# Last output-projection chunk in two token halves, with routing and gather of the first half inside the second

## The chip, the cores and the metric

One NeuronCore of a Trainium2 chip. The metric is the device time of one execution in microseconds (us). TensorE does matmuls, VectorE, ScalarE and GpSimd the elementwise work, and SyncE (SP) issues most of the DMA transfers. Each engine runs its own queue in order, and semaphores tie the queues together.

## The reference

One layer of an encoder: 256 tokens, model width D = 2048, fp32.

```
xn   = rms_norm(x)
zin  = xn @ w_in + b_in                      # hyena, spatial gating and two gates
y_hy = hyena_mixer(...); y_sg = spatial_gating(...)
merged = gate_hy * (y_hy @ w_hy_out) + gate_sg * (y_sg @ w_sg_out)
x = x + merged @ w_out                       # output projection
h = rms_norm(x)
p_grp = softmax(h @ w_rg + b_rg); grp = argmax(p_grp)        # 4 groups, top 1
le = (h @ w_re + b_re)[grp]; top_v, top_i = top_k(le, 2)      # 4 experts each, top 2
wts = p_grp[grp] * softmax(top_v)
x = x + sum over the two experts of wts * (silu(h @ w_gate) * (h @ w_up)) @ w_down
out = rms_norm(x)
```

## The kernel before

Every weight matrix is read in units of 256 rows by 512 columns (512 KB). SP loads a unit into a ring of raw slots. ScalarE copies it to a rounded high part `w_hi` and signals `hi_done`. VectorE subtracts to get the low part `w_lo` and signals `lo_done`. TensorE multiplies three products per 128 rows and per block of 128 tokens (high by high, high by low, low by high) and signals `unit_done`. `w_hi` and `w_lo` have four slots each (`SPLIT`), so a unit is split only when the unit four before it is finished on TensorE. SP, ScalarE and VectorE all walk the units in the same order. Further work is hung into that walk: `hooks[u]` runs after unit u on that engine.

The output projection has four chunks of 512 columns with eight units each (units 0 to 31 of the stage `E8`). For both token blocks together, a chunk c is followed by `residual(c)` on VectorE (the sum goes to `x2_tok`, then times the norm gain `g_ffn` to `wide`), `square(c)` on ScalarE, `h_transpose(c)` on TensorE, `h_evac(c)` on ScalarE and VectorE, and `router(c)` on TensorE (20 router columns). For chunks 0 to 2 these steps are hooked into the next chunk's units. For chunk 3 nothing follows to hook them into, and they stand one after another: transposes, copies and router, the inverse root mean square (a power on GpSimd), scaling of `wide`, logits, the choice of the group (`first_max`), prefix sums over the tokens by small matmuls, token positions, a one-hot permutation `perm` (`make_perm`), and a gather (matmuls with `wide` as stationary and `perm` as moving operand). The gather gives group 0's tokens as `mid_hi` and `mid_lo` (`gather_evac`). The choice of the experts and their weights runs on VectorE beside the gather. Then `comb_gather` gathers the weights.

The expert stage (`M8`) runs four groups of 96 units. For each expert there are eight gate units, eight up units and eight down units, with one token block of 128 slots (`CAP`). Its first four units are split at the end of the stage `E8` (units 32 to 35 there). A rule for groups of more than 128 tokens repeats the stage, decided by `rounds`.

Of the kernel before, what the change touches and what calls it, by code (L numbers as in the profile page):

```python
# [30 lines left out]
ALU = mybir.AluOpType  # L31
AX = mybir.AxisListType.X

P = 128
# [25 lines left out]

GATHER_AT, GATHER_BANK = [81, 84, 87, 90], [3, 0, 1, 3]
# [11 lines left out]
def build(nc, x, w_in, w_hy_out, w_sg_out, w_out, w_gate, w_up, w_down, b_in, filt_w3, hy_skip,  # L73
# [4 lines left out]
    with ctx:  # L78
# [6 lines left out]
        def region(name, words, *layouts):  # L85
# [83 lines left out]
            "conv_done", "dve_order", "f_arg", "f_mm", "f_sin", "filt_in", "filt_mm", "ga_hi", "ga_lo", "ga_mm",  # L169
# [6 lines left out]
            "ident_ready", "g_mix_in", "tables_in", "u_mm", "u_odd", "v_t", "var_ready", "vtok_ready",  # L176
# [179 lines left out]
        def _(act):  # L356
# [193 lines left out]
            def square(c):  # L550

                act.wait_ge(S["x_mid"], c + 1)
                for b in range(TB):
# [8 lines left out]

            hooks = {4: [lambda: m_evac(3, feat_hi[:, 6 * N:8 * N])]}
            for c in range(3):
                hooks[8 * c + 12] = [lambda c=c: square(c)]
                hooks[8 * c + 15] = [lambda c=c: h_evac(c)]

            hooks[34] = [lambda: square(3), lambda: h_evac(3)]
            splits(E8, 4, 36, hooks)

            act.wait_ge(S["rstd_ready"], 3)
            act.wait_ge(S["h_tr"], 4)
            for b in range(TB):
                nc.scalar.activation(wide_t[:, b], wide_t[:, b], ACT.Copy,
                                     scale=rstd[:, 2, b:b + 1]).then_inc(S["h_norm"], 1)

            act.wait_ge(S["r_mm"], 1)
            act.wait_ge(S["r_log"], 1)
            nc.scalar.activation(oh[:, 1], oh[:, 0], ACT.Exp).then_inc(S["r_exp"], 1)
            act.wait_ge(S["r_m12"], 1)  # L580
            nc.scalar.activation(stat[:, 16:18], stat[:, 14:16], ACT.Exp).then_inc(S["r_exp2"], 1)
# [11 lines left out]
            for q in range(4):  # L593
                gather_evac(0, q, 4 + q)
# [10 lines left out]
            def group(i8, i, first, last):  # L605
# [28 lines left out]
                hooks = {11: [lambda: silu(0)], 19: [perm_evac]}  # L634
                for e in range(1, PER):
# [30 lines left out]
            act.wait_ge(S["rstd_ready"], 4)  # L666
# [9 lines left out]
        def _(dve):  # L676
# [307 lines left out]
            for c in range(3):  # L984
                hooks[8 * c + 11] = [lambda c=c: residual(c)]
                hooks[8 * c + 15] = [lambda c=c: h_evac(c)]
            splits(E8, 4, 35, hooks)
            residual(3)
            h_evac(3)


            dve.wait_ge(S["sumsq2"], 4 * TB)
            link(V.tensor_reduce(stat[:, 4:6], stat[:, 48:56].rearrange("p (b c) -> p b c", b=TB), AX, ALU.add))
            mean_square(2, stat[:, 4:6])
            link(V.memset(posi[:, 8], -1.0))
            dve.wait_ge(S["rstd_ready"], 3)
            dve.wait_ge(S["r_mm"], 1)
            for b in range(TB):
                ins = V.scalar_tensor_tensor(logits[:, b], bank[:, 6 + b, 0:20], rstd[:, 2, b:b + 1], brt[:, b],
                                             ALU.mult, ALU.add)  # L1000
            link(ins)
# [17 lines left out]

            def make_perm(i):  # L1020
# [8 lines left out]
            first_max(G1, lg, mg)  # L1029
            dve.sem_inc(S["oh_ready"], 1)  # L1030
            link(V.tensor_tensor(oh[:, 0], lg, bc4(mg), ALU.subtract))
            dve.sem_inc(S["r_log"], 1)
            sel = lesel[:].rearrange("p b (g e) -> p b g e", g=GROUPS)
            for b in range(TB):
# [634 lines left out]
```

## Time and profile before

| what | value |
|---|---|
| median of 3 runs | 1281.73 us (1280.24 to 1282.8) |
| profiled execution, its own time | 1282.53 us |
| profiled execution, span from first to last instruction | 1280.6 us |
| TensorE busy | 97% of the span |
| VectorE busy | 75% |
| ScalarE busy | 58% |
| mean granted TensorE clock | 0.989 |

The profile is one execution. Busy time is that of records of instructions. A granted clock of 1.00 is 2.4 GHz, of 0.50 1.2 GHz. Matmul records overlap: a record lasts longer than the step from one to the next.

### The profile page before, as it was taken

To read this page: it belongs to the slowest core of one execution; us is meant where nothing else is said; L and a number is where in the kernel's file an instruction comes from. 1 tells how busy PE (TensorE), PEld (TensorE's weight loads), DVE (VectorE), ACT (ScalarE), POOL (GpSimd) and SP (SyncE) were. 2 spreads that over 40 slices of the span, in tenths; PEclk is the share of its full clock that TensorE was granted. 3 is DMA by queue.
4 is the path that set the end of the run, shared out by engine and by line. 5 is a ranking of instruction groups with operands and counts; after the bars stand their busy time and mean duration, and the time that the engine had idled before them with its cause. 6 is when DMAs were issued, how large, how long until landed. Compare 5 with 4: busy or idle time off the path is not lost.

```text
span 1280.6 us, 16842 instructions
## 1 busy us (share of the span) xinstructions
PE 1247.6 (97%) x5718; PEld 1023.5 (80%) x5718; DVE 966.2 (75%) x1036; ACT 746.0 (58%) x821; POOL 4.8 (0%) x9
## 2 busy tenths in 40 slices
PE   7999999999999999999998999999999999999994
PEld 5788888777877888888888888888888888888883
DVE  4657766667767855556555899799989999799986
ACT  4654444543343444444435877677767777677774
POOL 0000000000000000000000000000000000000000
PEclk9999999999999999999997999999999999999998
DMA  8586655644544566677556999899998999899972
GB/s 315 188 289 193 183 181 174 212 129 152 178 141 143 178 205 193 200 246 252 169 150 229 372 386 380 304 318 380 378 368 293 341 385 379 307 316 381 379 258 68
DMA packets 170571, 329.54 MB, mean 257 GB/s; under 512 B 11548, under 2 KB 12285, under 8 KB 169986
## 3 DMA queue, kind: packets, MB, share of 16 engines
q1 hardware_dynamic: 165280, 319.86, 73.0%
q10 hardware_dynamic: 5218, 8.74, 2.0%
q8 instruction: 42, 0.69, 0.2%
q14 instruction: 31, 0.25, 0.1%
HBM read 326.46 MB, written 2.10 MB: 257 GB/s over the span
## 4 chain that ended last, share of the span: by engine, by line
PE 96%; DVE 2%; ACT 1%; DMA 0%; issue 0%; DVEq 0%; ACTq 0%
PE bank L1205 28%; PE bank L1207 28%; PE bank L1206 28%; PE bank L1456 2%; PE bank L1325 2%; PE bank L1343 1%; PE bank L1317 1%; PE bank L1470 1%; PE bank L1511 1%; PE bank L1414 1%; PE bank L1471 1%; PE bank L1282 0%; DMA x_tok<-in_x 0%; PE bank L1403 0%; PE bank L1304 0%; DVE x_tok L1091 0%
## 5 line engine op out<-in xcount | busy, mean ns | idle before, releaser
L685 DVE TENSOR_TENSOR w_lo<-raw,w_hi 128x1024 fp32r<-128x1024 f32 x400 | 484.9, 1223 | 204.8 <-ACT w_hi L363 180.7
L363 ACT ACTIVATE w_hi<-raw 128x1024 fp32r<-128x1024 f32 x212 | 223.5, 1059 | 260.9 <-PE bank L1207 260.9
L1205 PE MATMUL bank<-w_hi,feat_hi 128*128 128x512 f32 x640 | 257.7, 403 | 3.7 <-DVE w_lo L685 3.7
L1205 PE MATMUL bank<-w_hi,mid_hi 128*128 128x512 f32 x640 | 251.3, 393 | 0.0
L1207 PE MATMUL bank<-w_hi,feat_lo 128*128 128x512 f32 x640 | 250.3, 391 | 0.0
L1206 PE MATMUL bank<-w_lo,feat_hi 128*128 128x512 f32 x640 | 250.0, 391 | 0.0
L1207 PE MATMUL bank<-w_hi,mid_lo 128*128 128x512 f32 x640 | 249.6, 390 | 0.0
L1206 PE MATMUL bank<-w_lo,mid_hi 128*128 128x512 f32 x640 | 249.1, 389 | 0.0
L685 DVE TENSOR_TENSOR w_lo<-raw_more,w_hi 128x1024 fp32r<-128x1024 f32 x192 | 232.8, 1224 | 20.8 <-ACT w_hi L376 5.9
L376 ACT ACTIVATE w_hi<-raw_more 128x1024 fp32r<-128x1024 f32 x192 | 202.4, 1061 | 60.0 <-PE bank L1207 60.0
L376 ACT ACTIVATE w_hi<-raw 128x1024 fp32r<-128x1024 f32 x188 | 199.2, 1061 | 54.8 <-PE bank L1207 54.8
L1205 PEld LDWEIGHTS bank<-w_hi,feat_hi 128*128 128x128 f32 x640 | 120.8, 189 | 31.5 <-issue 7.6
L1206 PEld LDWEIGHTS bank<-w_lo,feat_hi 128*128 128x128 f32 x640 | 120.9, 189 | 26.8 <-issue 2.9
L1207 PEld LDWEIGHTS bank<-w_hi,feat_lo 128*128 128x128 f32 x640 | 120.7, 189 | 25.7
L1207 PEld LDWEIGHTS bank<-w_hi,mid_lo 128*128 128x128 f32 x640 | 120.1, 188 | 25.3
L1206 PEld LDWEIGHTS bank<-w_lo,mid_hi 128*128 128x128 f32 x640 | 120.4, 188 | 24.5
L1205 PEld LDWEIGHTS bank<-w_hi,mid_hi 128*128 128x128 f32 x640 | 120.2, 188 | 24.6 <-DVE w_lo L685 0.3
L1205 PE MATMUL bank<-w_hi,act_hi 128*128 128x512 f32 x256 | 101.4, 396 | 0.2 <-DVE w_lo L685 0.2
L1207 PE MATMUL bank<-w_hi,act_lo 128*128 128x512 f32 x256 | 99.7, 390 | 0.0
L1206 PE MATMUL bank<-w_lo,act_hi 128*128 128x512 f32 x256 | 99.7, 389 | 0.0
L1207 PEld LDWEIGHTS bank<-w_hi,act_lo 128*128 128x128 f32 x256 | 48.1, 188 | 10.1
L1205 PEld LDWEIGHTS bank<-w_hi,act_hi 128*128 128x128 f32 x256 | 48.1, 188 | 10.0 <-issue 0.6
(191 smaller groups left out, 875.1 us busy)
## 6 DMA issues: line engine op xcount, KB each, us to landing
raw<-in_w_in SPq DMA_DIRECT2D x144, 512.0 KB, 4.4
raw<-in_w_gate SPq DMA_DIRECT2D x96, 512.0 KB, 5.6
raw_more<-in_w_up SPq DMA_DIRECT2D x96, 512.0 KB, 5.3
raw<-in_w_down SPq DMA_DIRECT2D x64, 512.0 KB, 5.9
raw_more<-in_w_down SPq DMA_DIRECT2D x64, 512.0 KB, 6.1
raw<-in_w_out SPq DMA_DIRECT2D x32, 512.0 KB, 4.6
raw_more<-in_w_gate SPq DMA_DIRECT2D x32, 512.0 KB, 5.8
raw<-in_w_up SPq DMA_DIRECT2D x32, 512.0 KB, 6.1
```

Of the source, the lines that this page charges most:

```text
L363: nc.scalar.activation(w_hi[:, u % SPLIT], raw[:, u % RAW], ACT.Copy).then_inc(hi_done, 1)
L376: nc.scalar.activation(w_hi[:, u % SPLIT], slot_m(u), ACT.Copy).then_inc(hi_done, 1)
L685: V.tensor_tensor(w_lo[:, u % SPLIT], slot(u), w_hi[:, u % SPLIT], ALU.subtract).then_inc(lo_done, 1)
L1205: mm(acc[b], hi[:, k, cols], w_hi[:, s, j], start=first, stop=False)
L1206: mm(acc[b], hi[:, k, cols], w_lo[:, s, j], start=False, stop=False)
L1207: last = mm(acc[b], lo[:, k, cols], w_hi[:, s, j], start=False, stop=last_k)
L1317: last = mm(bank[:, 4 + 2 * d + b], a2[:, d, b::2], w3s[:], start=True, stop=True)
L1325: last = mm(bank[:, 4 + 2 * f + b], dft_f[:, b, f * P:(f + 1) * P], rhs[b], start=True, stop=True)
L1343: last = mm(bank[:, 4 + j // 2, at:at + P], k_resp[:, 2 * f + b, j * P:(j + 1) * P], dft_i[:, 2 * f + b], start=f == 0, stop=f == 1)
L1414: last = mm(bank[:, 6 + b, 0:20], h_t[:, k, b * P:(b + 1) * P], wr[:, k], start=k == 0, stop=k == KD - 1)
L1456: last = mm(bank[:, dst, kk * CAP:(kk + 1) * CAP], wide_t[:, b, k * P:(k + 1) * P], perm[:, b], start=b == 0, stop=b == TB - 1)
L1470: mm(bank[:, dst], perm_t[:, b * P:(b + 1) * P], y_hi[:, q * N:(q + 1) * N], start=True, stop=False)
```

## The change

- Units 28 to 31 of the output projection (the second half of chunk 3) are run for token block 0 first and then for block 1 (`half`). The first four units of the chunk stay as they were. Every step after chunk 3 exists once per block: residual sum, square, transposes, copies, router, root mean square, scaling, logits, group choice, positions, permutation and gather. Block 0's steps, up to its position sums, are hooked between block 1's units; the gather of block 0 and block 1's steps follow.
- The gather of group 0 uses other PSUM banks (`GATHER_FIRST`) and accumulates block 0 first for all four column parts.
- The choice of the experts, their weights, the count of rounds and `comb_gather(0)` move into group 0 of the expert stage as hooks on VectorE, ScalarE and TensorE.
- In every `gemm`, TensorE waits for the high part of a unit, runs the products that need it alone, then waits for the low part and runs the third product.
- TensorE's register read of `rounds` moves from ahead of group 0 to after group 1.

```diff
@@ GpSimd
-            for n in range(4):
+            for n, (k, cols) in enumerate(((0, slice(0, TB)), (1, slice(0, TB)), (2, slice(0, 1)), (2, slice(1, 2)),
+                                           (3, slice(0, TB)))):
                 pool.wait_ge(S["var_ready"], n + 1)
-                pool.tensor_tensor(rstd[:, n], var[:, n], minus_half[:], ALU.pow).then_inc(S["rstd_ready"], 1)
+                pool.tensor_tensor(rstd[:, k, cols], var[:, k, cols], minus_half[:, cols],
+                                   ALU.pow).then_inc(S["rstd_ready"], 1)
@@ ScalarE
+            hooks[31] = [lambda: square(3, [0])]
+            hooks[32] = [lambda: h_evac_last(0), lambda: h_normed(0)]
+            hooks[34] = [lambda: square(3, [1]), lambda: h_evac_last(1), lambda: h_normed(1)]
             splits(E8, 4, 36, hooks)
...
+                if first and static_le(i, 0):
+                    hooks[7] = [route_exp]
@@ VectorE
+            residual_last(0)
+            rms(0)
+            h_evac_last(0)
+            splits(E8, 32, 33)
+            logits_group(0)
+            positions(0)
+            residual_last(1)
+            rms(1)
+            h_evac_last(1)
+            splits(E8, 33, 34)
+            logits_group(1)
+            route_group()
+            positions(1)
+            splits(E8, 34, 35)
+            for q in range(2):
+                gather_evac(0, q, GATHER_FIRST[q])
             splits(E8, 35, 36)
-            for q in range(4):
-                gather_evac(0, q, 4 + q)
-            combg_copy(0)
+            for q in range(2, 4):
+                gather_evac(0, q, GATHER_FIRST[q])
...
+                if first and static_le(i, 0):
+                    hooks = {4: [route_select], 5: [route_first], 6: [route_second], 8: [route_counts],
+                             11: [route_weights], 12: [route_comb], 16: [lambda: combg_copy(0)]}
@@ TensorE, gemm
-                    pe.wait_ge(lo_done, 8 * i8 + u0 + u + 1)
...
+                    pe.wait_ge(hi_done, 8 * i8 + u0 + u + 1)
                     for j in range(UK):
                         k = k0 + UK * u + j
                         for b in range(rows):
                             cols = slice(b * P, (b + 1) * P)
+                            mm(acc[b], hi[:, k, cols], w_hi[:, s, j], start=first and j == 0, stop=False)
+                            mm(acc[b], lo[:, k, cols], w_hi[:, s, j], start=False, stop=False)
+                    pe.wait_ge(lo_done, 8 * i8 + u0 + u + 1)
+                    for j in range(UK):
+                        k = k0 + UK * u + j
+                        for b in range(rows):
+                            cols = slice(b * P, (b + 1) * P)
+                            last = mm(acc[b], hi[:, k, cols], w_lo[:, s, j], start=False,
+                                      stop=final and j == UK - 1)
@@ TensorE
+            hooks[27] = [lambda: h_transpose(2)]
...
+            half(0, {29: [lambda: router(2)]})
+            half(1, {28: [lambda: h_transpose_last(0)], 29: [lambda: router_last(0)], 30: [lambda: position_sums(0)]})
...
+            gather_block(0, 0)
+            gather_block(1, 0)
+            h_transpose_last(1)
+            gather_block(2, 0)
+            router_last(1)
+            gather_block(3, 0)
+            position_sums(1)
+            for q in range(4):
+                gather_block(q, 1)
+            position_totals()
...
+                if first and static_le(i, 0):
+                    hooks[12] = [comb_first]
```

`half(b)` runs the four units' products for one block; `h_transpose_last(b)`, `router_last(b)`, `position_sums(b)`, `residual_last(b)`, `rms(b)`, `h_evac_last(b)`, `logits_group(b)` and `positions(b)` are the old steps for one block. `gather_block(q, b)` adds block b's part to column part q.

## Rows read from the trace of the kernel before

**Rows 1.** The page: span, and TensorE's busy time, share and instructions.
```profile
span 1280.6 us, 16842 instructions
...
PE 1247.6 (97%) x5718; PEld 1023.5 (80%) x5718; DVE 966.2 (75%) x1036; ACT 746.0 (58%) x821; POOL 4.8 (0%) x9
```
**Rows 2.** Timeline, TensorE, chunk 3: start, duration, engine, line, operation, tiles.
```profile
656.92 0.39 PE L1205 MATMUL bank<-w_hi,mid_hi 128*128 128x512 f32 x1
...
659.42 0.39 PE L1207 MATMUL bank<-w_hi,mid_lo 128*128 128x512 f32 x1
...
668.47 0.40 PE L1207 MATMUL bank<-w_hi,feat_lo 128*128 128x512 f32 x1
```
**Rows 3.** The chain of waits, 640 to 700: start, length, what.
```profile
649.81 1.70 PE bank L1414 x16
...
659.81 0.87 PE bank L1403 x8
...
668.90 1.24 DVE x_tok L972
...
677.90 0.40 DVE logits L999 x2
679.39 0.59 PE bank L1445 x2
```
**Rows 4.** Timeline, TensorE: first gather product, first expert matmul, a wait in group 0.
```profile
682.89 10.21 PE L1456 MATMUL bank<-perm,wide 128*128 128x128 f32 x64 [1.20 <-DVE perm L1024]
...
693.30 0.48 PE L1205 MATMUL bank<-w_hi,mid_hi 128*128 128x512 f32 x1
...
709.77 0.19 PEld L1205 LDWEIGHTS bank<-w_hi,mid_hi 128*128 128x128 f32 x1 [0.31 <-DVE w_lo L685]
```
**Rows 5.** Busy time by stretch; after POOL: granted clock, DMA share, GB/s.
```profile
668.90:671.50 2.60, 1.66 (x15) 1.56 (x14) 2.52 (x3) 1.34 (x4) 0.00 (x0) 1.00 0.51 91
671.50:674.20 2.70, 1.81 (x9) 1.45 (x9) 0.81 (x3) 0.85 (x2) 0.00 (x0) 0.54 1.06 410
...
682.90:688.00 5.10, 5.10 (x24) 5.10 (x25) 3.91 (x26) 0.80 (x2) 0.00 (x0) 0.50 0.57 208
688.00:693.40 5.40, 5.40 (x47) 5.40 (x47) 3.31 (x5) 1.46 (x3) 0.00 (x0) 0.93 0.36 97
...
1256.00:1258.00 2.00, 0.56 (x2) 0.48 (x3) 1.38 (x2) 0.49 (x2) 0.00 (x0) 1.00 0.00 0
```
**Rows 6.** Timeline, GpSimd, ScalarE and VectorE: prices of steps.
```profile
674.40 0.69 POOL L352 TENSOR_TENSOR rstd<-var,minus_half 128x2 f32<-128x2 f32 x1 [555.82 <-DVE var L692]
675.12 3.89 ACT L574 ACTIVATE wide<-wide,rstd 128x2048 f32<-128x2048 f32 x2 [0.23 <-POOL rstd L352]
...
679.73 1.28 ACT L579 ACT_TABLE_LOAD   x1 [0.72 <-DVEq L1032]
...
693.14 0.60 ACT L586 ACTIVATE mid_hi<-bank 128x512 fp32r<-128x512 f32 x1 [1.19 <-PE bank L1456]
...
980.61 5.77 DVE L685 TENSOR_TENSOR w_lo<-raw,w_hi 128x1024 fp32r<-128x1024 f32 x5
...
986.30 0.68 DVE L1091 TENSOR_TENSOR x_tok<-bank,x_tok 128x512 f32<-128x512 f32 x1
```
**Rows 7.** Timeline, VectorE: first and last of the expert selection and weighting.
```profile
679.75 0.26 DVE L1035 TENSOR_TENSOR lesel<-logits,oh 128x16 f32<-128x16 f32 x2 [0.15 <-DVE oh L1031]
...
687.93 0.17 DVE L1072 TENSOR_TENSOR comb<-comb,oh 128x8 f32<-128x8 f32 x1
```
**Rows 8.** Timeline, start of the kernel: first low part, first weight matmul.
```profile
10.00 1.23 DVE L685 TENSOR_TENSOR w_lo<-raw,w_hi 128x1024 fp32r<-128x1024 f32 x1
...
11.38 0.76 PE L1205 MATMUL bank<-w_hi,feat_hi 128*128 128x512 f32 x1 [3.72 <-DVE w_lo L685]
```
**Rows 9.** Waits, total, times, longest: TensorE for low parts, SP's queue for slots.
```profile
PE bank L1205 <- DVE w_lo L685: 3.9, 2, 3.7
...
SPq L246 <- DVE w_lo L685: 344.7, 365, 13.1
```

More of the change, by code:

```diff
@@ L548, in _, with square @@
             m_evac(2, feat_hi[:, 2 * N:4 * N])
-            def square(c):
-                act.wait_ge(S["x_mid"], c + 1)
-                for b in range(TB):
+            def square(c, blocks=range(TB)):
+                act.wait_ge(S["x_mid"], c + 1 + blocks[0])
+                for b in blocks:
                     nc.scalar.activation(sig[:, b], x2_tok[:, b, c * N:(c + 1) * N], ACT.Square,
@@ new lines, in positions, with route_counts @@
+            def positions(b):
+                dve.wait_ge(S["pos_mm"], b + 1)
+                link(V.scalar_tensor_tensor(pos[:, b], bank[:, 6 + b, 32:36], 1.0, G1[:, b], ALU.add, ALU.mult))
+                link(V.tensor_scalar(posi[:, 0:4, b], pos[:, b], 1.0, None, ALU.subtract))
+                V.tensor_scalar(perm[:, b], slots[:], posi[:, 0, b:b + 1], None, ALU.is_equal
+                                ).then_inc(S["perm_ready" if b else "perm_0"], 1)
+            def route_counts():
+                link(V.memset(posi[:, 8], -1.0))
@@ L1425, in m_last @@
                 m_transpose(3, 3)
-            hooks[1] = [m_last]
+            hooks = {1: [m_last]}
+            for c in range(2):
+                hooks[8 * c + 12] = [lambda c=c: h_transpose(c)]
+                hooks[8 * c + 17] = [lambda c=c: router(c)]
+            hooks[27] = [lambda: h_transpose(2)]
             for c in range(4):
@@ L1432, in _ @@
                 for q, (lhs, k0) in enumerate(((mid, 0), (feat, 4), (mid, 4), (feat, 12))):
+                    if c == 3 and q >= 2:
+                        break
                     if c == 0:
@@ L1449, in _, with half @@
-            mm(bank[:, 2, 64:68], ones[:], oh[:, 2, 1], start=False, stop=True).then_inc(S["pos_mm"], 1)
+            def half(b, hooks):
+                cols = slice(b * P, (b + 1) * P)
+                for n in range(4):
+                    u = 28 + n
+                    (hi, lo), k0 = ((mid, 4), (feat, 12))[n // 2]
+                    pe.wait_ge(lo_done, 8 * E8 + u + 1)
+                    for j in range(UK):
+                        k = k0 + UK * (n % 2) + j
+                        mm(bank[:, 2 + b], hi[:, k, cols], w_hi[:, u % SPLIT, j], start=False, stop=False)
+                        mm(bank[:, 2 + b], hi[:, k, cols], w_lo[:, u % SPLIT, j], start=False, stop=False)
+                        last = mm(bank[:, 2 + b], lo[:, k, cols], w_hi[:, u % SPLIT, j], start=False,
+                                  stop=n == 3 and j == UK - 1)
+                    if b:
+                        last.then_inc(unit_done, 1)
+                    elif n == 3:
+                        last.then_inc(S["e_half"], 1)
+                    for f in hooks.get(u, ()):
+                        f()
@@ new lines, in _, with gather_block @@
+            half(0, {29: [lambda: router(2)]})
+            half(1, {28: [lambda: h_transpose_last(0)], 29: [lambda: router_last(0)], 30: [lambda: position_sums(0)]})
+            def gather_block(q, b):
+                if b == 0:
+                    pe.wait_ge(S["perm_0"], 1)
+                    pe.wait_ge(S["h_norm"], 1)
+                    pe.wait_ge(S["x_mid"], 4)
+                    pe.wait_ge(S["h_ev_dve"], 4)
+                else:
+                    pe.wait_ge(S["perm_ready"], 1)
+                    pe.wait_ge(S["h_norm"], TB)
+                for kk in range(4):
+                    k = 4 * q + kk
+                    last = mm(bank[:, GATHER_FIRST[q], kk * CAP:(kk + 1) * CAP], wide_t[:, b, k * P:(k + 1) * P],
+                              perm[:, b], start=b == 0 and kk == 0, stop=b == TB - 1 and kk == 3)
+                if b:
+                    last.then_inc(S["ga_mm"], 1)
```

223 lines of the change are left out of this document (129 added, 94 removed).

## Prediction

> **What bounds the kernel now.** I read the page first: TensorE is busy for 97% of a span of 1280.6 us [rows 1], so the time is TensorE's queue plus its holes, and only an edit that fills a hole or removes TensorE work can pay. The chain of waits says where the hole is. The weight matmuls go one per 0.227 us (eleven steps from 656.92 to 659.42), until the last output-projection unit ends at 668.47 + 0.23 = 668.70 [rows 2]. Then the chain changes engines: residual add, norm gain, transposes, router, logits, positions, permutation, gather, comb [rows 3]. The first gather product starts at 682.89 and the first expert matmul at 693.30 [rows 4]. These 24.6 us are one serial chain in which both token blocks (128 tokens each) pass every step together. It is paid at a bad clock too. The granted clock is 1.00 until 671.5, about 0.5 from there to 688 (the 1.2 GHz level instead of 2.4), and 0.93 in the stretch after, so it rose near 688.8 [rows 5]. Before the fall, TensorE had done 1.7 us of 20-column router matmuls and then waited 1.1 us. Near the end it was busy for only 0.56 of 2.00 us, after dense matmuls, and the clock stayed at 1.00 [rows 5].
>
> I name block 0 and block 1 the two token halves, and "unit" one 256-row weight block: 12 matmuls (2.72 us) for both halves, 6 (1.36 us) for one half or one expert.
>
> **The second half of the last chunk.** Units 28 to 31 now run for block 0 and then for block 1: 48 matmuls either way, so nothing is saved or lost here. What is gained is that block 0's chain lies beside block 1's matmuls. Counting from 656.92, the start of unit 28 [rows 2]: transposes of chunk 2 take 0.87 and router(2) 1.70, both prices from places where the clock was full [rows 3]. Router(2) moves here from behind the chunk. Block 0 then ends at 656.92 + 0.87 + 4 x 1.36 + 1.70 = 664.93. The residual add starts 0.20 later, as it did at 668.90 [rows 3]. Its tile is now 128x512 and costs 0.68 by the nearest row [rows 6], the gain multiply the same, so the transposes may start at about 666.6. Block 1's unit 28 ends at 666.29, so TensorE waits 0.3; everything queued behind (units 29 to 31) waits with it. Four transposes (0.44, half of 0.87) and unit 29 reach 668.4. The transposed halves must by then be copied out: ScalarE has a square, a split (1.06) and the copy in front of it, which ends at 668.0 to 668.3 with a copy of at most 0.68. The margin is 0.1 to 0.4; I take no wait, and 0.3 as the bound. Router_last(0) is half of 1.70, 0.85; unit 30 ends at 670.6. The router's result is there at 669.5; from logits to the one-hot took 1.49 for two blocks (677.90 to TensorE's start at 679.39) [rows 3], one of whose two 0.2 us logits steps falls away, so 1.33: 670.85, a wait of 0.25. Position sums 0.2 (a pair of such records took 0.59 at half the clock [rows 3], so 0.3 at most) and unit 31 end the chunk at **672.4**. Wait: 0.55 in all, small work the same as before.
>
> **The tail.** At 672.4 two gather blocks of block 0 (0.90 each: ScalarE's copies of the gathered tiles came 0.60 + 1.19 = 1.79 apart at full clock, for two blocks [rows 6]) run while VectorE does 0.2 + 0.68 + 0.68 for block 1; TensorE is at 674.2 when the data are ready at 674.1. Transposes 0.44, gather 0.90, router_last(1) 0.85, gather 0.90: 677.3. Logits of block 1 take from 676.65 to 678.0: wait 0.7. Position sums 0.4 end at 678.4. Then permutation(1): TensorE waited 1.20 for three VectorE pairs [rows 4]; half of each pair goes, each 0.15 to 0.2 long but partly overlapped, and one 0.2 step for the weighting is put ahead, so 1.1: 679.5. The last 16 gather products cost 3.6, the totals 0.4: first expert matmul at **683.5** against 693.30, **9.8 earlier**. The inverse square root on GpSimd (0.69) and the scaling of the normalised block (3.89 for two, so 1.95) [rows 6] run beside gathers and end by 677.3, ahead of the second gather. Each queue keeps its order: GpSimd gets five powers instead of four with nothing behind them. The moved steps issue no DMA. SP's loads for expert units 8 to 15 wait for the end of unit 31, now 672.4 instead of 668.7, 3.7 later; unit 8 is wanted near 693, so they are hidden; without that cover the price is at most the 3.7.
>
> **Expert weighting in group 0.** The VectorE steps from the selection of expert logits (679.75) to the combined weights (end 688.1) take 8.4, some 2.5 of it the position steps and the wait for them; 5.9 stay [rows 7], and they were off the path under the gather. They now stand between VectorE's splits of expert units 4 to 16. A split costs 1.14 when back to back (5.77 for five, the last one 1.22) [rows 6] and TensorE takes 1.36 per unit, so VectorE regains 0.22 per unit and started a few us ahead. I followed it unit by unit. A unit's high part is started 0.2 after the unit four before it ends and takes 1.06; VectorE follows; TensorE can now do 4 of a unit's 6 matmuls (0.9) before it needs the low part. From 683.5 on TensorE wants the low parts of units 4, 5, 6, 7 at 689.9, 691.3, 692.6, 694.0. VectorE ends the gather's copies at 685.2. With 0.6 for the selection, 1.0 for the first maximum (five steps of 0.2) and 1.4 for the second behind units 4, 5 and 6, it has them at 687.4, 689.1, 691.3, 693.8: in time. ScalarE is held by the exponential's table load (1.28) [rows 6] and by the wait for the second maximum until 692.9; queued behind that wait is the split of unit 8, which comes at 694.0, its low part at 695.3, wanted at 695.3. Then the counts (1.15): unit 9 is wanted at 696.7 and there at 697.6, a wait of 0.9. Units 10 and 11 are there (698.7, 699.9). The weights (1.05) put unit 12 at 702.05 where 701.65 is wanted, 0.4; comb_first waits 0.1, and comb's matmuls (0.4, two pairs) now stand here: 1.8. Before, one wait of 0.31 stood in this stretch [rows 4]. Net **1.5 lost**. Bounds: 0 (comb against the old wait) and 5.9 (all of it uncovered). I take 1.5, as it is worked out by unit.
>
> The Trainium skill (ScalarE: Activation LUTs, "What ACT_TABLE_LOAD costs") charges a set switch a drain of some 1.4 us on top of the load. The row shows 1.28 [rows 6] and the trace no hole behind it, so the trace does not agree and the sum goes by the row; by the page it would be about 1.4 us worse.
>
> **The reordered unit.** In the whole span TensorE waited for low parts 3.9 us in total, 3.72 of it before its first weight matmul [rows 8, 9]. There it now waits for the high part: VectorE's split runs from 10.00 to 11.23 and TensorE can start at about 10.05, 1.3 before 11.38 [rows 8]. The work it brings forward is at the slow level (a record of 0.76 there, of 0.48 at the first expert matmul [rows 4, 8]). If the clock rises at the same instant, half of it is gained, 0.65; if it rises sooner with the work, 1.3. I take **1.0**. Elsewhere the reorder brings nothing, since nobody waited; the second wait per unit costs nothing either, as long as the part is there. The register read of the round count moves from ahead of group 0 to behind group 1: 0 to 0.5, taken as 0, since VectorE and ScalarE read theirs there without a hole (five splits in 5.77 run through it) [rows 6].
>
> **Sum.** 9.8 - 1.5 + 1.0 = 9.3. The profiled execution took 1282.53 and the median of the runs is 1281.73, 0.8 below it; so 1273.2 by the profile's own time and **1272.4** as a median.
>
> **Rivals.**
> *The clock falls again.* In the tail TensorE has 0.85 of router, 0.4 of position sums and waits of 0.7 and 1.1, with gathers between. Before, it fell behind 1.7 of router and 1.1 of waiting, and it was low for 5.9 us of gather (682.9 to 688.8) [rows 5]. Against it: 0.9 of gather stands directly ahead of the waits, and 1.4 of idleness in two did no harm near the end. If it falls at 679.5 and is low as long as it was in the gather, half of 5.9 is lost: 1275.3.
> The Trainium skill (TensorE: Matmul & The Clock Gate, "PE-mode transpose") says that transposes do not count as TensorE activity as matmuls do, which speaks for this rival. The nine transpose records in the stretch of the fall, at 0.54 [rows 5], neither prove nor refute it.
> *Group 0 hides nothing.* VectorE is the busiest follower there; if its lead is gone at once, 5.9 instead of 1.5 is paid: 1276.8. For it speaks that splits fill 1.14 of 1.36; against it the bought 0.9 per unit.
> *DMA takes it back.* The DMA engines idle 0.43 x 5.1 + 0.64 x 5.4 = 5.6 us in 682.9 to 693.4 [rows 5]. If the expert stage were DMA-bound, an earlier start would only wait later: 1281 to 1282. Against it: SP waited 344.7 us for free slots [rows 9], so loads wait for TensorE's progress.
> *Slower.* The clock falls at the first wait of block 1 (666.3) and stays low to the experts. Some 16.3 us of TensorE work lie there (4 units 5.4, gathers 7.2, transposes, routers and sums 3.7); each us at half speed costs one. From 9.3 us of it on, nothing is gained; all of it gives 1272.4 + 16.3 = 1288.7. Against it: four dense units break up that stretch.
>
> **Chances.** Forecast 0.55; its own range is 1270.5 to 1274. Clock 0.22; group 0 0.11; DMA 0.06; slower 0.06. A measurement here tells about 0.2% (2.6 us) from no change: the first three are faster (0.88), the fourth the same (0.06), the last slower (0.06). The range 1269.5 to 1277.5 holds the first three with the start term's bounds and a router wait of 0.3.
>
> **What would show it.** In the new profile: 48 matmuls of half units ending near 672.4; first expert matmul near 683.5; clock 1.00 from 660 to 700; TensorE waits of 0.7 and 1.1 before the second gather, of 0.9 near expert unit 9 and 0.4 near unit 12; first weight matmul near 10.1. A half clock behind 676, waits on low parts of over 3 us in group 0, or ScalarE waiting for loads would make the prediction wrong.

## The result, and the profile after

The changed kernel takes 1276.25 us (median of 7 runs, 1275.9 to 1278.44) against 1282.38 for the kernel before beside it (7 runs, 1278.88 to 1283.02). The ratio is 0.9965 [0.9954, 0.9976]: faster, by 0.24% to 0.46%. The forecast was 1272.4 us, a ratio near 0.993, so by the ratio about half of the forecast gain came. The profiled execution is one of the longer ones, 1278.13 us; against the profiled one of before (1282.53) it gains 4.4.

The page of the changed kernel answers to [rows 1]:

```profile
span 1276.3 us, 16872 instructions
...
PE 1244.6 (98%) x5718; PEld 1019.3 (80%) x5718; DVE 966.4 (76%) x1045; ACT 745.7 (58%) x822; POOL 5.6 (0%) x10
```

Both kernels run 5718 matmuls; the span is 4.3 us shorter. Where the gain came and where it went shows in the timeline of TensorE in the changed kernel (start, duration, engine, line, operation, tiles, wait ahead), which answers to [rows 2 to 4] and [rows 8]:

```profile
10.14 0.77 PE L1287 MATMUL bank<-w_hi,feat_hi 128*128 128x512 f32 x1 [2.46 <-ACT w_hi L366]
...
654.98 1.03 PE L1491 MATMUL bank<-ident,wide 128*128 128x128 f32 x8
...
670.93 1.95 PE L1599 MATMUL bank<-perm,wide 128*128 128x128 f32 x16
...
676.59 0.39 PE L1531 MATMUL bank<-oh,ones 128*128 128x4 f32 x2 [0.60 <-DVEq L1055]
...
677.98 5.47 PE L1599 MATMUL bank<-perm,wide 128*128 128x128 f32 x32 [0.78 <-DVE perm L1084]
683.28 0.51 PE L1537 MATMUL bank<-oh,ones 128*128 128x4 f32 x4
683.65 0.48 PE L1287 MATMUL bank<-w_hi,mid_hi 128*128 128x512 f32 x1
...
697.65 0.73 PE L1294 MATMUL bank<-w_lo,mid_hi 128*128 128x512 f32 x2 [0.43 <-DVE w_lo L700]
...
702.62 0.57 PE L1628 MATMUL bank<-comb,perm 128*128 128x4 f32 x4
...
707.22 0.38 PE L1705 MATMUL bank<-ident,perm 128*128 128x128 f32 x2
...
1249.01 0.65 PE L1634 MATMUL bank<-y_hi,perm_t 128*128 128x512 f32 x1 [1.87 <-DVE y_lo L1149]
...
1254.36 0.39 PE L1634 MATMUL bank<-y_hi,perm_t 128*128 128x512 f32 x1
```

The clock of the changed kernel by stretch (columns as in [rows 5]):

```profile
679.00:680.00 1.00, 1.00 (x8) 1.00 (x7) 0.25 (x2) 0.60 (x1) 0.00 (x0) 0.59 1.07 395
680.00:682.00 2.00, 2.00 (x12) 2.00 (x11) 1.13 (x3) 0.60 (x1) 0.00 (x0) 0.50 1.05 386
682.00:683.00 1.00, 1.00 (x8) 1.00 (x8) 1.00 (x2) 0.55 (x1) 0.00 (x0) 0.70 1.05 385
683.00:707.00 24.00, 23.55 (x109) 18.69 (x108) 20.81 (x46) 19.05 (x22) 0.00 (x0) 1.00 0.93 309
...
1249.00:1250.00 1.00, 0.99 (x3) 0.79 (x4) 0.00 (x0) 0.00 (x0) 0.00 (x0) 0.60 0.00 0
1250.00:1252.00 2.00, 2.00 (x6) 1.54 (x5) 1.71 (x3) 1.02 (x3) 0.00 (x0) 0.50 0.00 0
```

And VectorE and GpSimd at the very end of the changed kernel:

```profile
1260.44 1.29 DVE L1156 TENSOR_TENSOR x_tok<-bank,x_tok 128x512 f32<-128x512 f32 x2 [0.82 <-PE bank L1635]
1263.99 1.90 DVE L1189 TENSOR_TENSOR wide<-x_tok,gl_row 128x512 f32<-128x512 f32 x3 [2.27 <-issue]
...
1266.24 1.07 POOL L354 TENSOR_TENSOR rstd<-var,minus_half 128x2 f32<-128x2 f32 x1 [592.65 <-DVE var L707]
```

The kernel before: the transposition of `perm` that ends the row of group 0 below, and the same end, with the first and third scatter of group 3's own result. Here the scaling follows its residual addition without a hole:

```profile
715.39 0.38 PE L1547 MATMUL bank<-ident,perm 128*128 128x128 f32 x2
...
1257.43 0.50 PE L1470 MATMUL bank<-y_hi,perm_t 128*128 128x512 f32 x1 [1.71 <-DVE y_lo L1084]
...
1261.24 0.39 PE L1470 MATMUL bank<-y_hi,perm_t 128*128 128x512 f32 x1
...
1267.33 1.29 DVE L1091 TENSOR_TENSOR x_tok<-bank,x_tok 128x512 f32<-128x512 f32 x2 [0.83 <-PE bank L1471]
1268.65 1.89 DVE L1110 TENSOR_TENSOR wide<-x_tok,gl_row 128x512 f32<-128x512 f32 x3
...
1270.90 0.69 POOL L352 TENSOR_TENSOR rstd<-var,minus_half 128x2 f32<-128x2 f32 x1 [595.81 <-DVE var L692]
```

Set side by side, the two profiled executions give this account. A row's gain is how much more the changed kernel leads at the end of the stretch than at its start.

| stretch | before | after | gain | forecast |
|---|---|---|---|---|
| start to the end of unit 27 of chunk 3 | 656.92 | 654.98 | +1.94 | +1.0 |
| unit 28 to the first expert matmul | 36.38 | 28.67 | +7.71 | +9.8 |
| group 0 up to `perm`'s transposition | 22.09 | 23.57 | -1.48 | -1.5 |
| from there to the first scatter of group 3's own result | 542.04 | 541.79 | +0.25 | 0 |
| first to third of these scatters (the clock falls) | 3.81 | 5.35 | -1.54 | 0 |
| third scatter to final scaling (the hole) | 7.41 | 9.63 | -2.22 | 0 |
| final scaling to the end of the span | 11.95 | 12.31 | -0.36 | 0 |
| sum | | | +4.30 | +9.3 |

The last loss is the power on GpSimd, 1.07 for 0.69. Three things the forecast's sum had not: a fall of the clock in the tail and one at the end, and a hole of 2.27 us on VectorE for which the profile names nothing that it waits for.

### The profile page after: what moved, and what is told of

Its sections match the earlier page's. It is cut to its first block, busy times and chain, and to the rows that moved or that the text cites. A ratio compares the mean times of both kernels' runs of the same rounds, so it can differ in the third digit from the quotient of the medians.

```text
span 1276.3 us, 16872 instructions
## 1 busy us (share of the span) xinstructions
PE 1244.6 (98%) x5718; PEld 1019.3 (80%) x5718; DVE 966.4 (76%) x1045; ACT 745.7 (58%) x822; POOL 5.6 (0%) x10
## 4 chain that ended last, share of the span: by engine, by line
PE 51%; issue 47%; DVE 1%; ACT 0%; DMA 0%; POOLq 0%; DVEq 0%; POOL 0%; ACTq 0%
PE bank L1287 15%; PE bank L1288 14%; PE bank L1294 14%; PE bank L1413 2%; PE bank L1431 1%; PE bank L1405 1%; PE bank L1370 0%; PE bank L1502 0%; DMA x_tok<-in_x 0%; PE bank L1392 0%; PE bank L1317 0%; PE bank L1468 0%; PE bank L1349 0%; DVE z_all L798 0%; PE bank L1573 0%
## 5 line engine op out<-in xcount | busy, mean ns | idle before, releaser
L1287 PE MATMUL bank<-w_hi,feat_hi 128*128 128x512 f32 x632 | 254.6, 403 | 2.5 <-ACT w_hi L366 2.5
L1287 PE MATMUL bank<-w_hi,mid_hi 128*128 128x512 f32 x632 | 248.2, 393 | 0.0
L1288 PE MATMUL bank<-w_hi,feat_lo 128*128 128x512 f32 x632 | 247.1, 391 | 0.0
L1288 PE MATMUL bank<-w_hi,mid_lo 128*128 128x512 f32 x632 | 246.2, 390 | 0.0
L1294 PE MATMUL bank<-w_lo,mid_hi 128*128 128x512 f32 x632 | 190.4, 390 | 0.5 <-DVE w_lo L700 0.4
L1294 PE MATMUL bank<-w_lo,feat_hi 128*128 128x512 f32 x632 | 169.2, 389 | 0.0
L1288 PEld LDWEIGHTS bank<-w_hi,feat_lo 128*128 128x128 f32 x632 | 119.3, 189 | 26.6 <-issue 2.9
L1294 PE MATMUL bank<-w_lo,act_hi 128*128 128x512 f32 x256 | 78.9, 389 | 0.0
L1294 PEld LDWEIGHTS bank<-w_lo,act_hi 128*128 128x128 f32 x256 | 48.3, 189 | 10.2
```

The source lines that it names most:

```text
L1287: mm(acc[b], hi[:, k, cols], w_hi[:, s, j], start=first and j == 0, stop=False)
L1288: mm(acc[b], lo[:, k, cols], w_hi[:, s, j], start=False, stop=False)
L1294: last = mm(acc[b], hi[:, k, cols], w_lo[:, s, j], start=False, stop=final and j == UK - 1)
```

## The experiments

Each was timed in five rounds beside the kernel before, whose median was 1282.04 in the first group of four kernels (21 runs, 1278.82 to 1282.91), 1281.55 in the second (21 runs) and 1281.53 in the third (15 runs).

**1. The new order of products alone**, in the kernel before:

```diff
                     pe.wait_ge(hi_done, ...)
+                    (high by high, low by high of the whole unit)
+                    pe.wait_ge(lo_done, ...)
+                    (high by low of the whole unit)
```

> The kernel before with the new order inside a unit (high part first) and nothing else. The profile of the changed kernel shows its first weight matmul at 10.1 instead of 11.4 and unit 28 of the last chunk 1.8 us earlier than before. If that is the reorder's work, this kernel is 1.8 us faster than the kernel before (1.3 to 2.2; ratio near 0.9986), its first expert matmul is 1.8 us earlier, and the rest of the profile stands as it was, with the half clock between the chunk and the experts. Rival: the reorder also moves work elsewhere (its second wait per unit, or the pairing of products), then the total differs from 1.8 by 1 us or more at a place behind the start.

Measured 1280.41 us (1278.64 to 1282.01, 11 runs), ratio 0.9989 [0.9979, 0.9998], 1.6 us less. The first weight matmul and the first expert matmul of this kernel's timeline:

```profile
10.05 0.76 PE L1205 MATMUL bank<-w_hi,feat_hi 128*128 128x512 f32 x1 [2.46 <-ACT w_hi L363]
...
691.76 0.47 PE L1205 MATMUL bank<-w_hi,mid_hi 128*128 128x512 f32 x1
```

At the expert stage it leads by 1.54 (693.30 before, [rows 4]), at group 3's first own scatter by 2.07 (1255.36 against 1257.43). These leads compare one execution with one; the part on the start below shows how far executions of the same code lie apart there.

**2. The changed kernel without the second round**, that is without the tests on `rounds`, the loops behind them and the register reads:

```diff
-            with dve.If(more != 0):
-                ...                       # and the same on SP, ScalarE and TensorE
```

> The changed kernel without its rule for groups of more than 128 tokens (the branch at the end and the register reads for it are left out on every engine). Theory: the hole of 2.3 us on VectorE between the last residual sum and the final scaling, which the kernel before does not have, is the fetch of code behind the branch; without the branch it is gone, and this kernel ends 2.3 us earlier than the changed kernel, near 1274. Rival: the hole comes from a wait for data; then it stays, and the time with it. The two half-clock stretches of the changed kernel (679 to 682.5, 1249 to 1252.5) are not touched and may or may not show.

Measured 1272.96 us (1272.67 to 1276.03, 5 runs), ratio 0.9935 [0.9921, 0.9948]. Its final scaling starts at once:

```profile
1258.86 0.69 DVE L1139 TENSOR_TENSOR x_tok<-bank,x_tok 128x512 f32<-128x512 f32 x1 [0.16 <-PE bank L1604]
1259.59 1.89 DVE L1172 TENSOR_TENSOR wide<-x_tok,gl_row 128x512 f32<-128x512 f32 x3
```

**3. The kernel before without the second round**, the same edit.

> The kernel before without its rule for groups of more than 128 tokens, as the measure for the run above. Theory: the kernel before has no hole there, so leaving out the branch gains less than 0.5 us here. The difference between the two kernels without the branch is then what the change brings in its own stages, less what the clock takes: 6 to 8 us. Rival: the branch costs as much here at another place (ScalarE, SP); then this one gains 2 us too and the branch explains nothing of the shortfall.

Measured 1281.52 us (1278.63 to 1282.08, 11 runs), ratio 0.9995 [0.9986, 1.0004]. The branch costs the kernel before nothing that the runs show and the changed one 3.3 us by the medians (1276.25 to 1272.96), of which 2.27 is the hole. Without the branch on both sides the change gains 8.6 us (1281.52 - 1272.96), more than the expected 6 to 8 and near the forecast 9.3. So the hole is tied to the branch; why only in one kernel was still open.

**4. The tail's two waits filled** with 3 and 4 idle gather products into a bank that is overwritten (in the changed kernel):

```diff
             gather_block(3, 0)
+            filler(3)
             position_sums(1)
+            filler(4)
```

> The changed kernel with idle gather products put into TensorE's two waits of the tail (three ahead of the second block's position sums, four behind them, into a bank that nobody reads; the result does not depend on them). Theory: the half clock from 679 to 682.5 in the profile of the changed kernel comes from these waits; with TensorE busy through them the granted clock is 1.00 from 660 to 700, the 32 records of the second gather take 3.6 us instead of 5.5, and the first expert matmul comes 1.5 to 1.9 us earlier, less up to 0.3 by which the filling is longer than the waits. Rival: the clock falls all the same or somewhat later, as it did not depend on these waits; then the first expert matmul is 0 to 0.4 us later than in the changed kernel.

Measured 1275.95 us (1274.83 to 1276.48, 5 runs), ratio 0.995 [0.9937, 0.9964]. The last gather products take 3.79 instead of 5.47, at a granted clock of 1.00:

```profile
679.18 3.79 PE L1599 MATMUL bank<-perm,wide 128*128 128x128 f32 x32
```

The median moves by only 0.3, the longest run by 2.0. The clock held in this execution; that it held because of the idle products rests on the other filled kernels too (experiment 11). The small step of the median says that not each execution of the changed kernel lost the 1.7 us (5.47 - 3.79) that the profiled one did. The hole stood here too (2.13).

**5. Fifteen instructions ahead**, in the kernel before: the changed kernel has 15 more VectorE instructions ahead of the branch.

```diff
             V = nc.vector
+            for _ in range(15):
+                dve.sem_inc(S["dve_pad"], 1)
```

> The kernel before with 15 increments of an unused semaphore at the head of VectorE's program, while VectorE still waits for its first data (it starts at 10.0 us): its code after that point stands 15 instructions later, as it does in the changed kernel, which has 15 instructions more ahead of the branch round the second round. Theory (the hole of 2.27 us ahead of the final scaling is the loading of the code behind that branch, and depends on where the code stands): a hole of 2.1 to 2.3 us appears between the last residual addition and the final scaling, where the kernel before has none, and the time is about 2.2 us over the kernel before, 1284.2 us. Rival (the hole belongs to the changed order of work, whatever the place of the code): no hole, 1282.0 us.

Measured 1283.79 us (1281.3 to 1285.12, 11 runs), ratio 1.0019 [1.0009, 1.0029], 2.2 us more, and the hole is there, in a kernel whose work and order are those of before:

```profile
1265.20 1.29 DVE L1093 TENSOR_TENSOR x_tok<-bank,x_tok 128x512 f32<-128x512 f32 x2 [0.83 <-PE bank L1473]
1268.82 1.90 DVE L1112 TENSOR_TENSOR wide<-x_tok,gl_row 128x512 f32<-128x512 f32 x3 [2.32 <-issue]
```

What happens in it shows in the view of the DMA queues, which has a kind "instruction" (queue, packets, MB, share). In the hole of this kernel (1266.49 to 1268.82):

```profile
q14 instruction: 2, 0.02, 2.4%
```

In the hole of the changed kernel (1261.73 to 1263.99):

```profile
q14 instruction: 2, 0.02, 2.8%
```

In the kernel before, 1246 to 1248, some 20 us ahead of the branch, and no packet of this queue from there up to the scaling at 1268.65:

```profile
q14 instruction: 1, 0.01, 1.8%
```

The packets of this queue are of 8 KB (0.25 MB in 31 packets in the whole span). All seven kernels with the hole (the changed one and experiments 4, 5, 6, 8, 9 and 10) have two of them in it, and none in the 27 us ahead of it. The two kernels that jump without a hole (the kernel before and experiment 1) have their last one some 21 us ahead of the scaling and none between. This fits code that in the kernel before was loaded while VectorE still ran ahead of the branch, and that 15 instructions later is loaded only after the jump, while VectorE stands still. The view does not name the engine that a packet is for, so this step is inferred; that the hole depends on the place of the code is shown. Of such a step the Trainium skill (Runtime: NRT & Kernel Launch, "Instruction fetch mechanics") says that code is streamed in sequence in blocks, and that a taken branch to a target outside the loaded window waits for a fetch. The trace agrees: two packets and 2.1 to 2.5 us.

**6. 128 instructions ahead**, in the changed kernel, the same edit with 128.

> The changed kernel with 128 increments of an unused semaphore at the head of VectorE's program. Theory (code loading, dependent on the place of the code): the branch and its target stand elsewhere and the hole of 2.27 us goes to under 0.3; the time is 1274.0 us. Rival (the hole belongs to the changed order of work or to the branch itself): the hole stays at 2.1 to 2.3 us and the time at 1276.2 us. A price for the 128 increments themselves would show as a later first weight matmul (10.14 us in the changed kernel).

Measured 1280.07 us (1279.93 to 1282.1, 11 runs), ratio 0.999 [0.9981, 0.9999]. The theory's 1274.0 us failed: the hole stays (2.12), as the rival said. The increments have a price, which the expectation had left open: VectorE's first work moves from 9.08 to 13.10 us and the first weight matmul from 10.14 to 14.03, and the time is 3.8 more.

```profile
13.10 0.88 DVE L716 SCALAR_TENSOR_TENSOR feat_lo<-bank,g_mix,feat_hi 128x256 fp32r<-128x256 f32 x2 [13.10 <-issue]
...
1265.80 1.90 DVE L1191 TENSOR_TENSOR wide<-x_tok,gl_row 128x512 f32<-128x512 f32 x3 [2.12 <-issue]
```

So the hole depends on the place of the code (experiment 5), yet it is there not only 15 instructions on: of the places that were run with the jump (that of the kernel before, 15 on, 143 on, and that of experiment 8, with an edit of its own), only the first is without it. How many places are without it was not measured.

**7. The final scaling straight behind the test**, in the changed kernel, and a second copy of it behind the second round. The rule is kept.

```diff
-            with dve.If(more != 0):
-                (second round)
-            (final scaling)
+            with dve.If(more == 0):
+                final()
+            with dve.If(more != 0):
+                (second round)
+                final()
```

> The changed kernel with VectorE's last part (final scaling) written twice: once straight behind the test for no second round, so that the usual path jumps nowhere ahead of it, and once behind the second round. The rule for the second round is kept. Theory (the hole is the code behind the jump): the hole goes from 2.27 to under 0.3 us, final scaling starts about 1.3 us after the last residual addition starts, and the time is 1274.0 us, 2.2 less than the changed kernel. Rival (reading the register or comparing it costs the time): the hole stays near 2.2 us, 1276.2 us.

Measured 1273.85 us (1273.74 to 1274.41, 5 runs), ratio 0.9935 [0.9922, 0.9949]: 2.4 us under the changed kernel, no run of the one within the runs of the other. The register and a test are still there; only the jump ahead of the scaling is gone (that over the second round now comes behind it), and the hole with it:

```profile
1258.85 1.29 DVE L1156 TENSOR_TENSOR x_tok<-bank,x_tok 128x512 f32<-128x512 f32 x2 [0.83 <-PE bank L1643]
1260.18 1.90 DVE L1189 TENSOR_TENSOR wide<-x_tok,gl_row 128x512 f32<-128x512 f32 x3
```

**8. The weighting ahead of group 0 again**, in the changed kernel, in one piece on VectorE and ScalarE:

```diff
+            for step in (route_select, route_first, route_second, route_counts, route_weights, route_comb):
+                step()
...
-                    hooks = {4: [route_select], 5: [route_first], 6: [route_second], 8: [route_counts],
-                             11: [route_weights], 12: [route_comb], 16: [lambda: combg_copy(0)]}
+                    hooks = {16: [lambda: combg_copy(0)]}
```

> The changed kernel with the expert weighting (selection of the two experts, exponentials, counts, weights) taken out of the first group again and done ahead of its first split on VectorE, in one piece; all else as in the changed kernel. Theory (inside the group its small VectorE steps stand in the gaps of the splits, and cost only the waits of 0.43, 0.15 and 0.57 us seen there): ahead of the group some 5 us of small steps delay the splits, of which the weights split in advance cover part, so that the first group's transposition of the permutation comes 1 to 4 us later than in the changed kernel and the time is 1277 to 1280 us. Rival (the place of the weighting does not matter, TensorE has weights enough split in advance): 1275.5 to 1276.5 us.

Measured 1277.57 us (1277.16 to 1278.28, 5 runs), 1.3 more than the changed kernel. The time is in the expected range, the delay is not: group 0's stretch is 24.30 (683.42 to 707.72) instead of 23.57, so the place inside the group is worth 0.7, less than the 1 to 4 expected. A difference of 0.7 can be read here, since the stretch lies between 23.57 and 23.64 in the changed kernel and in experiments 2, 4, 6, 7, 10 and 11. One wait takes the place of the small ones:

```profile
691.69 0.73 PE L1295 MATMUL bank<-w_lo,mid_hi 128*128 128x512 f32 x2 [1.65 <-DVE w_lo L699]
```

**9. The old order of products**, in the changed kernel.

> The changed kernel with the old order of products inside a unit (high and low halves of one weight piece in turn). Theory (the new order earns its time once, at the head, where TensorE waits for the low half of the first pieces: 1.54 us to the first expert matmul when it was the only edit, 1.6 us in the whole): the first weight matmul returns from 10.14 to about 11.4 us, the stretch of the first group stays 23.6 us, and the time is 1277.9 us. Rival (the new order also starves or feeds the first group, where every low half is used at a later place in the unit): the first group's stretch changes by 0.5 us or more in either direction, and the time differs from 1277.9 by as much.

Measured 1278.83 us (1277.88 to 1279.9, 11 runs), 2.6 more than the changed kernel. The first weight matmul is back at 11.52, and group 0's stretch is 24.45 (684.90 to 709.35), 0.9 longer than with the new order, as the rival said, with waits at the eighth and tenth unit:

```profile
695.45 0.50 PE L1287 MATMUL bank<-w_hi,mid_hi 128*128 128x512 f32 x1 [0.74 <-DVE w_lo L700]
698.90 0.50 PE L1287 MATMUL bank<-w_hi,mid_hi 128*128 128x512 f32 x1 [0.40 <-DVE w_lo L700]
```

So the new order earns twice: at the head, and in group 0, where TensorE can do two thirds of a unit before VectorE's late low part.

**10. Tail and end filled**, in the changed kernel: experiment 4 and, ahead of group 3's first own scatter,

```diff
+                    pe.wait_ge(S["perm_t_s"], i + 1)
+                    for k in range(6):
+                        mm(bank[:, 3], perm_t[:, 0:P], act_hi[:, 1], start=True, stop=True)
```

> The changed kernel with idle products on TensorE (into a bank that is overwritten) in the two waits of the tail, 3 and 4 of them, and 6 more ahead of the first scatter of the last group, in the wait of 1.87 us there. Theory (the granted clock falls behind these waits in a part of the executions, 1.9 us in the tail and 1.5 at the end of the profiled execution): the granted clock stays at 1.00 in both stretches, the hole ahead of the final scaling stays, and the times lie at 1274.8 to 1276.0 us with no run over 1276.5. Rival (the clock's fall has another cause, or the idle products delay what follows as much as they save): the median stays at 1276.2 us or over, with runs to 1278.

Measured 1275.74 us (1274.8 to 1276.16, 5 runs), ratio 0.9956 [0.9942, 0.9969]. The clock is 1.00 in both stretches and no run is over 1276.2, but the median is 0.2 from that of experiment 4: what the end's idle products buy can't be told from nothing.

**11. All three together**: experiments 7 and 10 in one kernel.

> The changed kernel with VectorE's last part written straight behind its test, and idle products in the tail's two waits and ahead of the first scatter of the last group; the rule for the second round is kept. Theory (hole and clock are two separate losses that add): no hole, granted clock 1.00 in both stretches, 1272.2 to 1273.3 us, 0.5 to 1.6 under the kernel with the straight last part alone (1273.85). Rival (the idle products buy nothing beside it): 1273.6 to 1274.1 us.

Measured 1273.08 us (1272.45 to 1273.81, 5 runs), ratio 0.9938 [0.9924, 0.9951]: 3.2 under the changed kernel by the medians, and the lowest median of those that keep the second round. It is 0.8 under experiment 7 by the medians, but the ratio of experiment 7 to the kernel before beside it is 0.9935, with nearly the same interval: that the idle products add to the straight last part is not shown, and the rival stands. What they do to the clock is seen in the profiles. The clock of the tail in experiment 7:

```profile
678.00:680.00 2.00, 2.00 (x14) 2.00 (x15) 1.25 (x2) 0.60 (x1) 0.00 (x0) 0.73 1.06 390
680.00:683.00 3.00, 3.00 (x19) 3.00 (x18) 2.01 (x3) 1.14 (x2) 0.00 (x0) 0.61 1.05 386
```

and with the idle products:

```profile
678.00:680.00 2.00, 2.00 (x20) 2.00 (x19) 1.32 (x2) 0.56 (x1) 0.00 (x0) 1.00 1.03 387
680.00:683.00 3.00, 3.00 (x26) 2.91 (x25) 2.73 (x4) 1.83 (x4) 0.00 (x0) 1.00 1.06 391
```

Over all the profiled executions with the new tail: where the two waits stand open, the 32 records of the last 16 gather products took 5.46 or 5.47 us in four (the changed kernel, experiments 7, 8, 9) and 3.84 in two (experiments 2 and 6); where they are filled, 3.79 in all four (experiments 4, 10, 11 and 12).

**12. The same with the weighting spread**: the counts moved from unit 8 to 14, the second choice from 6 to 7, and ScalarE's exponentials from 7 to 8.

```diff
-                    hooks = {4: [route_select], 5: [route_first], 6: [route_second], 8: [route_counts],
-                             11: [route_weights], 12: [route_comb], 16: [lambda: combg_copy(0)]}
+                    hooks = {4: [route_select], 5: [route_first], 7: [route_second], 11: [route_weights],
+                             12: [route_comb], 14: [route_counts], 16: [lambda: combg_copy(0)]}
```

> The kernel with the straight last part and the idle products, and in the first group the weighting's steps spread differently: the second choice one unit later, the counts of tokens (needed only for the rule of the second round) moved from behind the eighth split to behind the fourteenth, with a semaphore of their own for the weights. Theory (the wait of 0.43 us at the tenth unit of the first group, and 0.15 later, are VectorE's small steps ahead of the splits of that unit): the wait goes and the first group's stretch, from its first matmul to the transposition of the permutation, falls from 23.6 to 22.9 to 23.2 us; the time 0.4 to 0.7 us under the kernel with the straight last part and the idle products. Rival (the wait moves to the following units): the stretch stays at 23.5 us or more and the time the same.

Measured 1273.9 us (1272.86 to 1274.01, 5 runs), no less than experiment 11. The theory failed and the rival came: the wait at the tenth unit is gone and one of 0.52 stands later; the stretch is 23.64 (681.81 to 705.45), as long as in the changed kernel:

```profile
704.88 0.73 PE L1303 MATMUL bank<-w_lo,mid_hi 128*128 128x512 f32 x2 [0.52 <-DVE w_lo L700]
```

So other places between the units did not shorten the stretch. That the amount of VectorE's work sets the loss fits this, but no run changed the amount.

## Why the prediction was wrong

**The sum failed by what it left out.** The prediction added 9.8 - 1.5 + 1.0 and took the profile of before for all that comes behind group 0, which put that stretch at nothing without a reason. Its one term that touches the branch is the register read of the round count, taken as 0; the jump that hangs on it was not looked at. The end of the kernel changed without any edit to its work: VectorE's program grew by 15 instructions ahead of a branch, and a hole opened behind the jump. That is 2.27 us in the profile and 2.4 by experiment 7. No rival had it. It is shown from both sides: put into the kernel before by 15 increments (+2.2), taken out of the changed one by removing the jump (-2.4).

**Chunk and tail: the chain was right, the clock was not.** From the end of unit 27 to the first gather the forecast was 15.5 and it took 15.95, in experiment 2 16.00; the tail was forecast at 11.1 and took 11.08 in experiment 2, where the clock held (671.59 to 682.67). So experiment 2 took 27.08 in place of 26.6, a gain of 9.3 where 9.8 was forecast. In the profiled execution of the changed kernel the clock fell to the 1.2 GHz level behind the waits of 0.60 and 0.78 and the tail took 12.72, which leaves a gain of 7.71. Both gains are counted from the 36.38 of one execution. Without the change the same stretch took 36.37 in experiment 1, but 34.74 in experiment 3 and 35.22 in experiment 5, so 36.38 is its long end: in experiment 3 the clock was back some 3 us earlier and the gather took 8.77 instead of 10.21. A part of the forecast 9.8 was thus the luck of the execution that it was read from. The fall in the changed kernel is the rival "the clock falls again", held at 0.22 and priced at 2.9, and the half clock behind 676 that the prediction named as a sign against itself; it came in four of six profiled executions with open waits, at 1.6 to 1.7. Both forecast waits (0.7 and 1.1) were there, a little shorter. What the prediction set against the rival, that waits near the end of the kernel had done no harm before, did not bear: there, too, the clock fell in the changed kernel's profiled execution, and cost 1.54. In other executions with the same wait of 1.87 or 1.88 it held until the third scatter (experiments 1, 2, 4, 6, 7 and 8). What decides it is open. The nine records that the prediction took for transposes in the stretch of the fall are eight transposes and one router matmul.

**Start.** 1.0 was taken between 0.65 and 1.3. The pairs of single executions show more, 1.54 with the edit alone and 1.94 here, but the kernel before is not steady at this place. With the old order unit 27 ended at 655.97 to 657.15 in four profiled executions (the kernel before, experiments 3, 5 and 9), with the new order at 654.75 to 656.07 in nine (all others but experiment 6). The means, 656.56 and 655.30, lie 1.3 apart, at the upper bound, so the profiles do not show that the term was wrong. One source of the spread is how long the first weight matmuls stay slow, with records of 0.63 in place of 0.39. The last such record in the kernel before and in experiment 5, whose code for TensorE is the same:

```profile
15.78 0.63 PE L1206 MATMUL bank<-w_lo,feat_hi 128*128 128x512 f32 x1
...
13.67 0.63 PE L1209 MATMUL bank<-w_hi,feat_lo 128*128 128x512 f32 x1
```

The column of the granted clock reads 1.00 there throughout, so the slow stretch shows in the records alone. The first matmul came as forecast (10.14 against "near 10.1").

**Group 0** was right in its sum, -1.48 against -1.5, and near in its parts: waits of 0.43 and about 0.15 for 0.9 and 0.4, the comb matmuls 0.57 for 0.4. (Each wait also lengthens the step behind it: by the starts of the matmuls the two stops cost 0.70 and 0.29.) "Elsewhere the reorder brings nothing" was wrong as a statement on the order: without it group 0 would lose 0.9 more (experiment 9). The unit-by-unit working had used that, so the sum held. The upper bound of 5.9 was far off: even with all of the weighting ahead of the group only 0.7 more is lost (experiment 8).

**GpSimd.** The power took 1.07 instead of 0.69. It took 1.06 to 1.09 in all thirteen other profiled executions, those of experiments 1, 3 and 5 among them, whose work there is that of before. So the 0.69 of the one profile of before is the exception, and the 0.36 in the table is no cost of the change. VectorE's last scaling starts ahead of the power in the thirteen and behind it in the one; that this is the cause is only argued.

**What remains.** The changed kernel is 3.85 over the forecast (1276.25 - 1272.4). Of this 2.4 goes with the jump, which is shown. With the hole out and the waits filled the median is 1273.08, 0.7 from the forecast; the 0.8 between experiments 7 and 11 would be the clock's share, but the ratios beside the kernel before do not bear that difference out.

## What to carry to other kernels

A branch that jumps over a large body can cost a wait behind the jump (2.1 to 2.5 us here), and an edit on that engine ahead of it can change whether it does: put the usual path straight behind the test and the rare one last. When a forecast ends with "the rest stays as it is", look at each engine's jumps between the edit and the end. Where the clock has been seen to fall behind short waits after thin work on TensorE, idle products in them are worth a try: here the dense work behind the waits stayed at full clock in all four filled profiles. Price the fall as a chance, from more than one execution, since the median moved by only 0.3. And take the length of a slow stretch of the kernel before from several executions too.

## What the runs showed of the hardware

- VectorE stood still for 2.1 to 2.5 us behind a jump over the code of the second round in seven kernels, with two 8 KB packets of the instruction queue q14 in each hole. At another place of the same code the jump cost nothing (no hole between 1268.62 and 1268.65 in the kernel before).
- 128 increments of a semaphore at the head of VectorE's program delayed its first work by 4.0 us (13.10 against 9.08); 15 of them did not delay it (9.08 against 9.06).
- With the same tail and the same waits the granted clock fell in four profiled executions and held in two: 32 gather records took 5.46 or 5.47 us against 3.84.
- With the same code for TensorE the first weight matmuls stayed slow until about 16.2 us in one execution and 14.1 in another.
